# DMA transposes from ScalarE's queue for x and the three norms, with two edits to the static order

## The diff under test

Every subtile of x and of the three norms is transposed by one DMA from SBUF to SBUF, issued in ScalarE's stream, in place of eight TensorE transposes into a PSUM bank and a copy. The attention weights (`Pb`) and p (`pbuf`) are still transposed on TensorE. The steps that read `actT` now name it among what they use, so that the placement looks at its estimated finish; the steps of the transposes ask for no PSUM bank any longer. The placement takes 6.0 us in place of 2.5 us, beside the bytes over 220 GB/s, for the landing of a load issued by Pool. In the order of the `fring` blocks, the four blocks of the mixer's output (`oa`, `ol`) of tile t come behind the five embedding blocks of tile t-1.

```diff
@@ Prog.op
-            o.fin = fr + 2.5
+            o.fin = fr + (6.0 if eng == "pool" else 2.5)
@@ order of the fring blocks
         if t < NP:
-            fg_seq += [(t, b) for b in MIXB]
+            fg_seq += [(t, b) for b in MIXB[:7]]
+            if t == 0:
+                fg_seq += [(t, b) for b in MIXB[7:]]
         if t >= 1:
 ...
             fg_seq += [(t - 1, b) for b in PLEB]
+            if t < NP:
+                fg_seq += [(t, b) for b in MIXB[7:]]
@@ ln_steps
-                Step(("Lf",) + key, f, lambda: ("nb%d" % st["nb"],), lambda: a_sets(akey, s), (), nbank=1,
+                Step(("Lf",) + key, f, lambda: ("nb%d" % st["nb"],), lambda: a_sets(akey, s), (),
@@ transpose_in
-        bk = take_bank()
-        v = psb[bk].rearrange("p (k t) -> p k t", k=8)
-        for k in range(8):
-            tp(v[:, k, 0:nt], src[0:nt, k * 128:(k + 1) * 128], identb[0:nt, 0:nt],
-               sname + IDB, ("ps%d" % bk,))
-        cp(eng, a_buf(akey)[:, :, s * 128:s * 128 + nt], v[:, :, 0:nt], ("ps%d" % bk,), (a_name(akey, s),),
-           k=0.6)
+        dst = a_buf(akey)[:, :, s * 128:s * 128 + nt]
+        tn = a_name(akey, s)
+        P.op("act", lambda e: e.dma_start_transpose(out=dst, in_=src[0:nt, :]), sname, (tn,), dsem="t" + tn,
+             nbytes=nt * D * 2)
@@ tx_steps
-            out.append(Step(("Tx", t, s), fn, xb_of(i)[1], lambda ak=ak, s=s: a_sets(ak, s), pre, nbank=1,
+            out.append(Step(("Tx", t, s), fn, xb_of(i)[1], lambda ak=ak, s=s: a_sets(ak, s), pre,
@@ mixer: projections for k and v
-        inp.append(Step(("k", t), fk, ("rope",), ("tmp0", "tmp1"), kpre, nbank=1, fgb=(kkey,)))
+        inp.append(Step(("k", t), fk, lambda: a_names(ak) + ("rope",), ("tmp0", "tmp1"), kpre, nbank=1, fgb=(kkey,)))
...
-            inp.append(Step(("v", t, s), fv, (), ("Vz%d" % (1 + s),), vpre, nbank=1, fgb=(kkey,)))
+            inp.append(Step(("v", t, s), fv, lambda s=s: (a_name(ak, s),), ("Vz%d" % (1 + s),), vpre, nbank=1, fgb=(kkey,)))
@@ mixer: projections for the LRU
-            uses = {"x1": (), "x2": ("xbuf",), "x3": ("xc%d" % j,), "r": ("lruT%d" % cc, "xc%d" % j),
-                    "c1": ("LU%d" % j, "LS%d" % j), "g1": (), "g2": ("xc%d" % j,), "g3": ("xc%d" % j,),
+            uses = {"x1": lambda: a_names(ak), "x2": ("xbuf",), "x3": ("xc%d" % j,), "r": ("lruT%d" % cc, "xc%d" % j),
+                    "c1": ("LU%d" % j, "LS%d" % j), "g1": lambda: a_names(ak), "g2": ("xc%d" % j,), "g3": ("xc%d" % j,),
```

More of the change, by code:

```diff
@@ L1387, in build @@
                 w = when(s)
-                if w <= now + 0.05:
+                if w <= now + (0.05 if bgw is None or bgw > now + 0.1 else 0.05):
                     pick = h
```

## The computation

```python
h = LN1(alpha*x + 0.5*SwiGLU_1(x))               # D_FF = 2816
z = h @ w_in                                     # q | k | v | x_lru | gate_lru, 1792 columns
A = sink_attention(rope(q), rope(k), v)          # window 128, chunks of 64
B = rg_lru(conv4(x_lru)) * gelu(gate_lru)
h = LN2(alpha*h + concat(A, B) @ w_out)
h = LN3(alpha*h + 0.5*SwiGLU_2(h))
y = h + sigmoid(h @ w_ple_gate) * (p @ w_ple)    # p: 256 wide
```

## The kernel as it stood

| what | value |
|---|---|
| median of 3 runs | 5449.04 us (5448.19 to 5754.71) |
| the profiled execution's own time | 5440.37 us |
| its span, slowest of 8 cores | 5438.7 us |
| spans of the 8 cores | 5403.5 to 5438.7 us |
| granted TensorE clock, mean of each core | 0.970 to 0.973 |
| TensorE (PE) busy | 4994.7 us, 92% |
| VectorE (DVE) busy | 3356.9 us, 62% |
| ScalarE (ACT) busy | 1768.1 us, 33% |
| GpSimd (POOL) busy | 1086.7 us, 20% |
| chain that ended last, by engine | PE 73%, DMA 8%, DVE 8%, issue 6%, ACT 3% |
| DMA moved | 893.10 MB, mean 164 GB/s |
| packets' share of 16 engines' span | hardware queue 46.4%, software queue 7.9% |

### Its profile

How to read it: one execution, slowest core, us unless ns; L and a number is a source line. 1 busy time by engine, 2 the same in 40 slices (tenths; PEclk the granted TensorE clock), 3 DMA queues, 4 the chain that set the end, 5 groups by cost and what they waited for, 6 DMA issues and landing times.

```text
span 5438.7 us, 84589 instructions; the slowest of 8 cores (5403.5 to 5438.7 us)
## 1 busy us (share of the span) xinstructions
PE 4994.7 (92%) x25961; PEld 2392.5 (44%) x26471; DVE 3356.9 (62%) x5607; ACT 1768.1 (33%) x2954; POOL 1086.7 (20%) x1264
## 2 busy tenths in 40 slices
PE   6797989999989999999999999999999999999967
PEld 3343444444444444444444444444444444444433
DVE  3366756747576475766747576674747658484753
ACT  1133433424242242433424243342424334242431
POOL 1114122221212211122221112222112222111221
PEclk8898999999999999999999999999999999999989
DMA  9867876464534645455454545545454554545442
GB/s 209 196 154 162 208 208 168 153 179 156 174 116 158 188 147 185 149 184 160 151 180 147 187 148 182 161 150 179 147 186 149 177 167 141 180 147 181 140 118 97
DMA packets 272167, 893.10 MB, mean 164 GB/s; under 512 B 36816, under 2 KB 45584, under 8 KB 271728
## 3 DMA queue, kind: packets, MB, share of 16 engines
q1 hardware_dynamic: 240336, 823.15, 46.4%
q0 software_dynamic: 31392, 64.50, 7.9%
HBM read 875.00 MB, written 77.09 MB: 175 GB/s over the span
## 4 chain that ended last, share of the span: by engine, by line
PE 73%; DMA 8%; DVE 8%; issue 6%; ACT 3%; POOL 1%; SPq 0%; DVEq 0%; ACTq 0%; POOLq 0%
PE ps_all L346 70%; PE ps_all L350 3%; DMA pbuf<-p 3%; DMA bring<-wbg 2%; DVE hbuf L389 2%; DVE lnst L556 2%; DVE ft L389 1%; DMA rope_c<-rope 1%; DMA wsb<-bring 1%; DVE hid L380 1%; ACT ft L372 1%; DMA gbuf<-ln_g 0%; DVE Pb L385 0%; ACT P L372 0%; POOL hbuf L380 0%
## 5 line engine op out<-in xcount | busy, mean ns | idle before, releaser
L346 PE MATMUL ps_all<-actT,bring 128*128 128x512 bf16 x11000 | 2538.5, 385 | 111.0 <-DMA bring<-wbg 57.0
L346 PEld LDWEIGHTS ps_all<-actT,bring 128*128 128x128 bf16 x11264 | 1101.9, 99 | 1402.1 <-issue 174.4
L346 PE MATMUL ps_all<-bring,hid 128*128 128x512 bf16 x5479 | 1255.2, 381 | 15.9 <-DMA bring<-wbg 5.3
L372 ACT ACTIVATE ft<-ps_all 128x512 f32<-128x512 f32 x748 | 428.6, 573 | 2022.4 <-PE ps_all L346 1857.4
L389 DVE SCALAR_TENSOR_TENSOR ft<-ft,ps_all 128x512 f32<-128x512 f32 x748 | 490.2, 655 | 586.9 <-ACT ft L372 562.0
L346 PEld LDWEIGHTS ps_all<-bring,hid 128*128 128x128 bf16 x5632 | 546.5, 98 | 653.8 <-issue 32.2
L389 DVE SCALAR_TENSOR_TENSOR hbuf<-hbuf,ps_all 128x512 f32<-128x512 f32 x384 | 246.5, 682 | 687.8 <-PE ps_all L346 686.3
L380 DVE TENSOR_TENSOR hid<-ft,ps_all 128x512 bf16<-128x512 f32 x704 | 479.0, 680 | 105.4 <-PE ps_all L346 80.3
L380 POOL TENSOR_TENSOR hbuf<-hbuf,gbuf 128x1024 f32<-128x1024 f32 x192 | 499.3, 2614 | 152.8 <-ACT hbuf L372 152.2
L346 PE MATMUL ps_all<-actT,fring 128*128 128x512 bf16 x1622 | 380.2, 379 | 27.0 <-ACT actT L394 21.3
L385 POOL TENSOR_SCALAR lnst<-lnst 128x1 f32<-128x1 f32 (+1 forms) x195 | 47.7, 244 | 1698.9 <-DVE lnst L558 1698.9
(11 more groups left out here) (128 smaller groups left out, 3993.6 us busy)
## 6 DMA issues: line engine op xcount, KB each, us to landing
bring<-wsb SPq DMA_DIRECT2D x960, 512.0 KB, 3.9
fring<-wsf SPq DMA_DIRECT2D x256, 512.0 KB, 5.3
bring<-wbg POOLq DMA_DIRECT2D x64, 512.0 KB, 15.7
wsb<-bring SPq DMA_DIRECT2D x64, 512.0 KB, 9.9
hbuf<-x SPq DMA_DIRECT2D x64, 512.0 KB, 5.7
y<-hbuf SPq DMA_DIRECT2D x64, 512.0 KB, 8.0
gbuf<-ln_g SPq DMA_DIRECT2D x48, 512.0 KB, 4.2
gbuf<-ln_b SPq DMA_DIRECT2D x48, 512.0 KB, 4.7
```

The source lines that it names most:

```text
L346: return P.op("pe", lambda e: e.matmul(out, lhsT, rhs, start=start, stop=stop), reads, writes, cost=(max(0.056, fsz(rhs) * 0.00042), 0.165 ...
L372: return P.op("act", lambda e: e.activation(out, in_, func, **kw), reads, writes, cost=acost(out, func))
```

## On the chip

Change in run time: +1.7%.

| | before | after |
|---|---|---|
| range of the runs | 5430.69 to 5456.75 us | 5532.73 to 5551.29 us |
| median of all 6 runs | 5452.90 us | 5656.64 us |
| ratio, 95% interval | | 1.0173 [1.0138, 1.0208] |
| span of the profiled execution | 5438.7 us | 5533.1 us |
| TensorE busy / not busy | 4994.7 / 444.0 us | 4918.5 / 614.6 us |

The kernel became 1.7% slower.

The account below looks back on a forecast made before the run. TensorE, busy for 92% of the span, was taken to bound the kernel. The sum was 5449 - 140 - 25 - 25 - 55 + 130 = 5334, say 5330 us, 8 times in 10 between 5190 and 5620.

Parts of the forecast that it names:

- 2,080 transposes taken off it: TensorE's stream: 161 us at 77 ns each, counted as 140 us because modelled ends run into the following matmul.
- The wait for p: TensorE's 17 stops for the load of p, 89.7 us: counting Pool's loads 3.5 us later gives 55 us back.
- The block order priced at nothing: Order of the embedding blocks: no gain or loss, as weights in that ring hardly hold TensorE.
- Half of TensorE's 54.5 us for the cast before its transposes: TensorE's wait for the cast: about half stays, as a wait for the same data one step later; 25 us gained.
- its 24.9 us for the copies: TensorE's wait for the copies out of PSUM: goes with the copies, counted as 25 us gained.
- two joints in a tile: First norm to mixer, last norm to embedding: no slack, so transpose latency adds 16 x 2 x 4 = 130 us.
- 4 us more than planned: Each transpose's landing at the joints: estimated at 8 us, where the placement counts 2.5 us plus 1.2 us.
- the 8 us assumed: Landing time of a DMA transpose, estimated above the 3.9 to 5.7 us of plain 512 KB loads.
- the strongest way to the other side: Transposes take 15 us or hold ScalarE 3 us: 350 or 390 us of waits, about 5,580 us; slower by over 2%: 0.30.

## Afterwards

### Why the prediction missed

The prediction was 5330 us, faster; measured was 1.7% slower, 5532.73 to 5551.29 us against 5430.69 to 5456.75 us.

**The main cause.** The DMA transposes cost 3.3%: with all 260 put back on TensorE, and the order found anew for that, the time against the kernel before goes from 1.0173 to 0.9842. What came with them (the later landing time for Pool's loads, the block order, the steps that name `actT`) gains 1.6%. Between the profiles with the DMA transposes and with none, means of the six cores in each whose traces lack no matmul record, the span is 175 us longer (5333.2 to 5508.5). TensorE's time without work grew by 248 us (345.0 to 592.7) and its busy time fell by only 72 us (4988.2 to 4915.8). The transposes had taken 125 us of it, from each start to the next. Of the difference, 41 us are the clock: TensorE was busy at its lower level for 200 us instead of 118 us, and half of the 82 us more is lost. Some 12 us are not accounted for.

**Step by step.**

- TensorE bounds the kernel, and 2,080 transposes taken off it leave its stream: right. Foreseen were 161 us by their busy time, which fell by 159.7 us, and 140 us were counted because modelled ends run into the next matmul. From start to start the transposes had taken 125 to 127 us, so the allowance was right and a little small.
- The wait for p, 89.7 us, would shrink by 55 us once the placement counts later landings: right. It shrank by 84 us (to 5.3 us), but not by this alone. In the mean of the cores it was 83 us before, 33 us with the later landing and the old block order, and 13 us with both edits: some 50 us by the landing time, 20 us by the order.
- The block order priced at nothing: too low. With the old order put back the kernel took about 0.95% more, 52 us.
- Half of TensorE's 54.5 us for the cast before its transposes, and its 24.9 us for the copies, would go: swallowed by the next point, since TensorE now waits 305.9 us for landed transposes.
- **The step that failed is the price of the transposes, put at 130 us as "two joints in a tile" with 4 us more than planned each.** In the steady tiles the size came out near, by luck. Most transposes landed sooner than the 8 us assumed (median 5.0 us for a norm, 6.6 us for x), but at the joint of the first norm and the mixer two transposes of the next tile's x follow the last one of the norm, and that one landed after 12 to 14 us (medians of the cores, 1400 to 4750 us), while at the other joint TensorE mostly waited about 1 us or less (slowest core). Between 700 and 4750 us its waits for landed transposes were 114 us, mean of the cores, some 9 us a tile against the 8 foreseen. Not in the sum were 90 us of such waits in the first 700 us and 84 us after 4750 us. And a transpose does not cost only its landing. Issuing it holds ScalarE for 1.23 us at the least and up to 26 us, 498 to 549 us in all, which the placement books at 0.08 us each; the cast buffers and those for x stay held until it has landed; and behind both, ScalarE empties PSUM late. TensorE's wait for that grew from 15.8 us (all on TensorE) to 99.2 us, nearly all of it before 2060 us. The prediction named a landing of 15 us and this hold, at some 3 us each, as the strongest way to the other side, and left both out of the sum.
- The prediction had no term for the clock: TensorE's stops came with a lower granted clock, 0.98 instead of 1.00 in the middle stage, and over the whole kernel this cost the 41 us above.

**Where it falls.** Not at the start alone, where it is most visible: TensorE's first matmul comes at 59.9 us instead of 17.9 us, but with the first x alone put back on TensorE the kernel gains under 15 us, as the next transposes run into the same crowd (DMA engines at 0.89 in the first 700 us) and hold ScalarE for 23 us twice. With tiles 0 and 1 and the sample tile on TensorE it gains 59 us, 1.6 us for each of 36 transposes; the other 224 cost 121 us, 0.54 us each. Per steady tile, the time between last stores is 318 us before, 313 us after, and 308 us with everything on TensorE: 16 of these DMAs save 8 to 10 us of TensorE's work (128 transposes at 60 ns from start to start, or 77 ns of busy time) and so cost 13 to 15 us.

**Is it the wait for the result?** Not by necessity. With TensorE doing its own transposes and 160 DMA transposes beside them that nothing reads, the kernel took 3.3% more than without them (ratio 1.0171 to the kernel before, against 0.9842), 1.1 us for each. So the hold of ScalarE, the held buffers and the traffic, with the order that the placement then finds, suffice for a loss of this size. How they share it stays open. In the changed kernel about a third of the waits for landed transposes is late issue (106 to 116 of 270 to 317 us), and most of the rest is time after the issue. Issuing the transposes from another queue, keeping the transposes of x away from the last one of the norm, or telling the placement of the 1.23 us, was not tried. The likeness of 1.0173 and 1.0171 is chance: the two kernels hold different numbers of transposes.

### What to carry to other kernels

Before work is moved from a busy engine to a DMA, price three things beside the landing: how long the issuing instruction holds its engine's stream, what stands behind it there (here the drains of PSUM that TensorE waits for), and how long the source buffer stays taken. Ask too what is issued right behind the transfer that is waited for: the median landing (5.0 us here) hides the one at the joint (12 to 14 us). The busy time of the page shows none of this; the durations of the queue's own rows (ACTq) and "who waited for it" do. When several edits come in one diff, undo the suspected one alone: here edits that gain 1.6% together were hidden behind a loss of 3.3%, and the undone version is the fastest one measured (5342.27 to 5359.04 us).

### What the runs showed of the hardware

- A DMA transpose of 128x1024 bf16 from SBUF to SBUF occupied ScalarE's stream for 1.23 us at the least, also with no other transpose in flight, where a plain transfer issued by SyncE showed a median of 0.32 us. Where the one before had not landed and the DMA engines were crowded (0.89 in the first 700 us), the two longest took 23 and 26 us.
- Three transposes in flight together landed together: the first, issued 1.6 and 6.3 us ahead of the others, took 16.5 us, against a median of 5.0 us.
- A DMA transpose landed 5.0 us after issue (median of 194) against 4.2 us for a plain load of twice the bytes, and took 2.5 times the engine time per byte. The Trainium skill, "VectorE: DVE Perf Modes", The three transpose paths, puts one 128x128 bf16 block at 390 ns on TensorE and 1309 ns by DMA, a ratio of 3.4. Here 77 ns of TensorE's busy time for a block stand against 5.0 / 8 = 0.63 us of landing, a ratio of 8. A single transpose lasts 219 ns in the trace of the kernel before; they overlap, and the eight blocks of one DMA land in one transfer, so neither of the two is a block by itself.
- TensorE's clock went with its waits. In the middle stage (2060 to 4750 us, means of the six cores that lack no matmul record) it had 44 us without work and a granted clock of 0.999 with all transposes on TensorE, 99 us and 0.988 in the kernel before, 121 us and 0.985 with all as DMAs, and 128 us and 0.978 with the 160 DMAs that nothing reads.
